# Moving the end of the RWKV output (bonus and gate) to GpSimd and halving the filler pieces of TensorE

## The chip, the cores and the metric

The kernel runs on one core of one Trainium2 chip. The metric is the device time of one execution in microseconds (us). TensorE is called PE, VectorE DVE, ScalarE ACT and GpSimd POOL.

## What is computed

Two layers of a decoder trunk over 256 tokens and 1024 channels, all in float32. One layer, cut to what matters here:

```python
p   = x @ w_in                      # 1024 -> att, 2048 gate columns, r, k, v and low-rank inputs
y_a = dsa_sparse_mqa(...)           # 8 heads, top-64 of 256 keys, softmax; then @ w_oa
# RWKV-7, 16 heads of 64; per head and step:
state = state*w_t + (state @ -kk_t) b_t^T + v_t k_t^T ;  y_t = state @ r_t
y   = (y - mu) * rsqrt(var + GN_EPS) * g_lnx + b_lnx      # per head
y   = y + sum(r*k*r_k) * v                                # the bonus
y_b = (y * g) @ w_ob                                      # g: the output gate
x   = LN(alpha*x + (g_a*y_a + g_b*y_b) @ w_out)
x   = LN(alpha*x + conv_glu_ffn(x))
```

## The kernel before

The program is written by hand, one instruction list per engine, joined by semaphores. Each layer has a front part, then the RWKV part in four rounds (`GROUPS = 4`, 256 of the 1024 channels each, so eight rounds in all; g is the round within its layer), then the output products and the feed-forward part. The functions called below are those printed at the end of this section.

**A round on PE** (`wkv(r, fill)`, L960 on). It forms Gram matrices, inverts a unit-triangular 64x64 matrix in the levels 1 to 5, and passes the state through four chunks of 64 tokens. In a level, PE makes W from X for two halves of four units (`W{lev}0`, `W{lev}1`), ACT copies each W from PSUM to SBUF (`levels`, L1447), PE makes XW from it, DVE merges that into X (L1858, a predicated copy) and transposes it to Y (L1862), and the next level needs both. Between these small, dependent products `fill(n)` runs the filler of gap n. Level `lev` has the gaps 2+2lev (after the first W half) and 3+2lev (after the first XW half), chunk c the gaps 14+3c (before its Q), 15+3c (between Q and the state/y products, which need ACT's copy of Q) and 16+3c (after them).

**The filler** is independent work: dense products of the next round's r, k, v, of the attention gates, and in the last round (g = 3) of `oa`, the attention's output weights. A weight block is 128x1024: eight 128x128 parts, each multiplied in three passes (high and low parts of the float32 weights and inputs), 24 matmuls of 256 columns. `pair_pieces` cuts a block into two pieces of 12 matmuls; `LEVEL_GAPS` and `CHUNK_GAPS` say, piece by piece, into which gap it goes; a round has 16 pieces. Other filler has fixed gaps: `OUT_GATE` (7 for g > 0), `BONUS` (9 for g > 0, which needs ACT's `yn` of the round before), `PROBS` (11, which needs DVE's normalised probabilities, the bonus product `bv`, and ACT's copy of the gate `g`), `SQUARES` (12, all rounds but the last, needs ACT's squares `kk2`), `VALUES` (13).

**Split weights.** Before a block is used, ACT casts it to its high part (`mids_up_to`, L1325) and DVE subtracts (L1733). Only two high parts are held (`NM = 2`), so the cast for block m waits until block m-2 has been used; `mid_gaps`/`mids_by` turn the gap lists into places in ACT's and DVE's order. A weight ring of `RING = 4` slots is refilled by SyncE when a slot's block is used. After the rounds, `split_blocks` take their parts from `splits_up_to` (L1377 on ACT, L1992 on DVE) out of the same ring.

**The end of y.** The y of round r is finished during round r+1: DVE centres it, ACT squares it, DVE sums the variance, POOL takes the power -1/2 (L693), DVE scales (`y_scale`, L1937), PE turns it back (in `XW2`), ACT applies scale and bias (`y_norm`, L1423), and DVE's `y_out` adds the bonus and multiplies by the gate (L1943, L1945). Only then may ACT overwrite the gate buffer with the next round's gate (L1634). The y of a layer's last round is finished after its rounds; PE turns it back before the last `oa` block (`y_back`).

**Order on ACT** in levels 2 and 3 of a round: the copies of W2, `y_norm` of the round before, `att_exp` (the softmax's exponentials, L1431), then the copies of W3 (L1447, the two halves), the gate copy (L1634), the scaled copy of the next k (L1314). **Order on DVE**: level 2, `y_out` of the round before, `att_norm` (L1977, L1981), level 3, `bonus` (L1950), the shifted add of the next k (L1724), level 4. In the last round ACT also casts the first half of the attention output (L1645) between its copies of levels 4 and 5.

## Time and profile before

| | |
|---|---|
| runs | 1119.85, 1120.96, 1121.90 us; median 1120.96 us |
| profiled execution | 1123.28 us, of which the span from first to last instruction is 1121.1 us |
| PE busy | 1084.5 us, 97% of the span |
| DVE / ACT / POOL busy | 811.3 (72%) / 569.9 (51%) / 53.5 us (5%) |
| mean granted PE clock | 0.987 of full speed |

Read it so: PE is nearly always busy, so only two things can change the time, the work on PE and the moments in which PE waits. The second layer's rounds lie at about 645 to 701, 701 to 755, 755 to 810 and 810 to 861 us from the start of the span. A row of the timeline is start, duration, engine, line, operation, output<-input, shape and count; what stands in brackets is the time for which the engine sat idle before it, and what ended that.

### The profile page before, as it was taken

What the parts mean: (1) busy time and instruction counts of PE and PEld (TensorE: products, weight loads), DVE (VectorE), ACT (ScalarE), POOL (GpSimd) and SP (SyncE); (2) the same over time, 40 slices, a digit from 0 to 9 for tenths busy, and PEclk for the clock granted to TensorE, in tenths of its full rate; (3) what the DMA queues carried; (4) which work ended last, traced back from release to release, by engine and by line L of the source; (5) the groups of instructions that cost most, each with busy time, mean ns of one, the idle gap of its engine ahead of it and who ended that gap; (6) DMA issues with size and microseconds to landing.
All of it is one profiled execution on the core that took longest, in us unless ns stands there. A gap on an engine that the chain in (4) does not pass through costs nothing. (4 is left out here: it accounts for less than half of the span.)

```text
span 1121.1 us, 31887 instructions
## 1 busy us (share of the span) xinstructions
PE 1084.5 (97%) x13568; PEld 984.3 (88%) x13568; DVE 811.3 (72%) x1483; ACT 569.9 (51%) x1008; POOL 53.5 (5%) x49
## 2 busy tenths in 40 slices
PE   8999999999999999999999999999999999999996
PEld 7878888888898999998898888888889979999985
DVE  2678787868576887774557887878775778777745
ACT  3654555555454555553246445555554446555531
POOL 0000000000000000000100000000000010000000
PEclk9999999999999999999999999999999999999999
DMA  8433222222464566665364322222215736555651
GB/s 298 158 106 123 77 89 77 88 96 87 166 229 151 188 189 188 190 203 193 138 237 142 113 93 92 86 93 71 96 60 193 227 126 225 188 189 189 205 190 57
DMA packets 45526, 165.58 MB, mean 148 GB/s; under 512 B 5169, under 2 KB 5425, under 8 KB 45137
## 3 DMA queue, kind: packets, MB, share of 16 engines
q1 hardware_dynamic: 42736, 154.03, 41.3%
q0 software_dynamic: 1504, 7.47, 2.2%
q8 instruction: 108, 1.77, 0.6%
q10 hardware_dynamic: 1152, 2.10, 0.6%
q14 instruction: 26, 0.20, 0.1%
HBM read 160.44 MB, written 3.15 MB: 146 GB/s over the span
## 5 line engine op out<-in xcount | busy, mean ns | idle before, releaser
L755 PE MATMUL ps<-x_tok_r,mid_hi 128*128 128x256 f32 x576 | 175.9, 305 | 0.5 <-DVE ring_r L1733 0.5
L757 PE MATMUL ps<-x_tok_r,ring_r 128*128 128x256 f32 x576 | 162.2, 282 | 0.0
L756 PE MATMUL ps<-yb_hi,mid_hi 128*128 128x256 f32 x576 | 162.2, 282 | 0.0
L755 PEld LDWEIGHTS ps<-x_tok_r,mid_hi 128*128 128x128 f32 x576 | 108.8, 189 | 9.0 <-issue 1.4
L1733 DVE TENSOR_TENSOR ring_r<-ring,mid_hi 128x1024 fp32r<-128x1024 f32 x80 | 96.9, 1211 | 20.6 <-ACT mid_hi L1325 20.3
L756 PEld LDWEIGHTS ps<-yb_hi,mid_hi 128*128 128x128 f32 x576 | 109.1, 189 | 0.7 <-issue 0.7
L757 PEld LDWEIGHTS ps<-x_tok_r,ring_r 128*128 128x128 f32 x576 | 109.0, 189 | 0.0
L1325 ACT CAST mid_hi<-ring 128x1024 fp32r<-128x1024 f32 x80 | 83.8, 1048 | 44.8 <-PE ps L757 35.1
L1992 DVE TENSOR_TENSOR rs_ks_r<-ring,tha_kkn_r 128x1024 fp32r<-128x1024 f32 x44 | 53.9, 1225 | 21.9 <-ACT tha_kkn_r L1377 21.9
L1992 DVE TENSOR_TENSOR w_lo<-ring,w_hi 128x1024 fp32r<-128x1024 f32 x42 | 51.5, 1225 | 23.4 <-ACT w_hi L1377 23.3
L1992 DVE TENSOR_TENSOR vs_dC_r<-ring,b_k_r 128x1024 fp32r<-128x1024 f32 x44 | 53.7, 1220 | 17.4 <-ACT b_k_r L1377 17.4
L1992 DVE TENSOR_TENSOR X_Y_r<-ring,arc_r 128x1024 fp32r<-128x1024 f32 x42 | 51.3, 1221 | 17.9 <-ACT arc_r L1377 17.9
L1377 ACT CAST tha_kkn_r<-ring 128x1024 fp32r<-128x1024 f32 x44 | 45.9, 1044 | 33.1 <-PE ps L757 33.1
L1858 DVE COPY_PREDICATED X_Y<-masks,ps 128x256 f32<-128x256 uint32 (+1 forms) x80 | 33.1, 413 | 38.1 <-PE ps L935 18.4
L1377 ACT CAST b_k_r<-ring 128x1024 fp32r<-128x1024 f32 x44 | 45.9, 1043 | 20.2 <-PE ps L757 19.8
L1377 ACT CAST arc_r<-ring 128x1024 fp32r<-128x1024 f32 x42 | 43.8, 1044 | 23.7 <-PE ps L757 19.3
L756 PE MATMUL ps<-oT_r,tha_kkn_r 128*128 128x256 f32 x192 | 54.4, 283 | 0.0
L756 PE MATMUL ps<-oT_r,arc_r 128*128 128x256 f32 x192 | 53.6, 279 | 0.0
L756 PE MATMUL ps<-oT_r,b_k_r 128*128 128x256 f32 x192 | 53.6, 279 | 0.0
L756 PE MATMUL ps<-oT_r,w_hi 128*128 128x256 f32 x192 | 53.6, 279 | 0.0
L1377 ACT CAST w_hi<-ring 128x1024 fp32r<-128x1024 f32 x42 | 43.8, 1044 | 14.8 <-PE ps L757 14.8
L755 PE MATMUL ps<-xT_r,tha_kkn_r 128*128 128x256 f32 x176 | 50.3, 286 | 0.1
(485 smaller groups left out, 3350.8 us busy)
## 6 DMA issues: line engine op xcount, KB each, us to landing
ring<-stream_dram SPq DMA_DIRECT2D x281, 512.0 KB, 3.5
lora_w<-lora_dram POOLq DMA_DIRECT2D x2, 1536.0 KB, 7.4
W_bt<-rpar_dram POOLq DMA_DIRECT2D x4, 512.0 KB, 5.2
kt_V<-rpar_dram POOLq DMA_DIRECT2D x4, 512.0 KB, 6.7
x_tok<-x_dram SPq DMA_DIRECT2D x2, 512.0 KB, 5.0
v_saved_dram<-vs_dC ACTq DMA_DIRECT2D x4, 256.0 KB, 4.2
x_tok<-x_dram SPq DMA_DIRECT2D x1, 1024.0 KB, 6.0
vf<-v_saved_dram ACTq DMA_DIRECT2D x4, 256.0 KB, 3.7
```

Of the source, the lines that this page charges most:

```text
L755: pe.matmul(dst, lh, rh, start=start, stop=False)
L756: pe.matmul(dst, lh, rl, start=False, stop=False)
L757: return pe.matmul(dst, ll, rh, start=False, stop=stop)
L1325: act.copy(mid_hi[m % NM][:, :], ring[:, n % RING, :]).then_inc(*act_mid.inc(l, m))
L1377: act.copy(w_hi[m % NS], ring[:, n % RING, :]).then_inc(*act_split.inc(l, m))
L1733: dve.tensor_tensor(rounded["ring"][:, k, :], ring[:, k, :], f32(mid_hi[m % NM][:, :]), ALU.subtract).then_inc(*dve_mid.inc(l, m))
L1858: dve.copy_predicated(out, mask, src).then_inc(*dve_wkv.inc(r, name))
L1992: dve.tensor_tensor(w_lo[m % NS], ring[:, n % RING, :], f32(w_hi[m % NS]), ALU.subtract).then_inc(*dve_split.inc(l, m))
```

## The change

1. POOL gets `y_out` for the rounds with g < 3: an addition and a multiplication of 128x512 float32, with its waits. DVE keeps it for g = 3 and loses it in six of the eight rounds. ACT's gate copy and DVE's next `bonus` now wait for POOL.
2. On ACT, `y_norm` goes from behind level 2 to behind the first W copy of level 3; `att_exp` from behind level 2 to behind level 3; the gate copy from behind level 3 to behind the first W copy of level 4.
3. On DVE, `att_norm` goes from ahead of level 3 to behind it.
4. A piece is two of the eight parts (6 matmuls) instead of four, so there are 32 pieces a round. For g = 0 the gap lists are the old ones with each entry doubled. For g = 1 and 2 one of the two halves that would be in gap 8 is in gap 9. For g = 3 the same, and one half moves forward to gap 12 and the halves behind it are spread to gap 24: the gaps 15, 18 and 21 hold 6 matmuls instead of 12, gap 24 holds 12 instead of none. With it the end of the first `oa` pair goes from gap 19 to gap 20, which moves DVE's `gated_o(0)` from chunk 2 to chunk 3 and ACT's and DVE's preparation of the last `oa` block behind chunk 2's Q (`mids_by`).

The diff, cut to its changed lines with one line around each:

```diff
@@ -81,8 +81,10 @@
...
-LEVEL_GAPS = [[1, 5, 6, 7, 9, 10]] + [[0, 1, 5, 6, 8, 10]] * (GROUPS - 1)
-CHUNK_GAPS = [[14, 15, 17, 18, 19, 20, 21, 22, 23, 24]] * (GROUPS - 1) + [[14, 15, 16, 17, 18, 19, 20, 21, 22, 23]]
+LEVEL_GAPS = ([[1, 1, 5, 5, 6, 6, 7, 7, 9, 9, 10, 10]] + [[0, 0, 1, 1, 5, 5, 6, 6, 8, 9, 10, 10]] * (GROUPS - 2)
+              + [[0, 0, 1, 1, 5, 5, 6, 6, 8, 9, 10, 10, 12]])
+CHUNK_GAPS = ([[14, 14, 15, 15, 17, 17, 18, 18, 19, 19, 20, 20, 21, 21, 22, 22, 23, 23, 24, 24]] * (GROUPS - 1)
+              + [[14, 14, 15, 16, 16, 17, 17, 18, 19, 19, 20, 20, 21, 22, 22, 23, 23, 24, 24]])
 OA_EARLY = 2
@@ -100,7 +102,7 @@
...
     return [-GAPS] * FIRST_MIDS + [GAPS * g + gap_of(g, i) for g in range(GROUPS)
-                                   for i in range(1, 4 * len(round_pairs(g)), 2)]
+                                   for i in range(3, 8 * len(round_pairs(g)), 4)]
@@ -118,7 +120,7 @@
...
-    ends = [(p, gap_of(g, 4 * i + 3)) for i, p in enumerate(round_pairs(g))]
+    ends = [(p, gap_of(g, 8 * i + 7)) for i, p in enumerate(round_pairs(g))]
     if c is None:
@@ -562,8 +564,9 @@
...
                                   for c in range(NCH)], []))
-        dve_y = by_round("dve_y", ["y", "m", "m2", "yc", "v8", "yr", "yb1", "yb"])
-        pool_y = by_round("pool_y", ["rstd"])
+        last_round = lambda r: r % GROUPS == GROUPS - 1
+        dve_y = Steps(sem("dve_y"), [["y", "m", "m2", "yc", "v8", "yr"] + ["yb1", "yb"] * last_round(r) for r in range(R)])
+        pool_y = Steps(sem("pool_y"), [["rstd"] + ["yb1", "yb"] * (not last_round(r)) for r in range(R)])
@@ -664,6 +667,17 @@
...
                 pool.tensor_tensor(rn[:, :], ssm[:, :], half[:, 0:8], ALU.pow).then_inc(*pool_prep.inc(r, "rn"))
+            def y_out(r):
+                g = r % GROUPS
+                pool.wait_ge(*act_y(r, "yn"))
+                pool.wait_ge(*dve_bv(r, "bv"))
+                pool.wait_ge(*act_g(r, "g"))
+                pool.tensor_tensor(flat(yt), flat(yt), flat(bv), ALU.add).then_inc(*pool_y.inc(r, "yb1"))
+                pool.wait_ge(*pool_y(r, "yb1"))
+                pool.tensor_tensor(flat(yb[:, GB * g:GB * g + GB, :]), flat(yt), flat(gT), ALU.mult
+                                   ).then_inc(*pool_y.inc(r, "yb"))
@@ -692,6 +706,8 @@
...
                                        ).then_inc(*pool_y.inc(r, "rstd"))
+                    if not last_round(r):
+                        y_out(r)
                 norm_rows(l, "A")
@@ -720,20 +736,20 @@
...
                             pe.wait_ge(*dve_parts(l, f"o{k0 // 4}"))
-                        for kb in range(k0, k0 + 4):
+                        for kb in range(k0, k0 + 2):
                             c = slice(kb * P, kb * P + P)
...
                         w = slot(l, *name)
-                        for kb in range(k0, k0 + 4):
+                        for kb in range(k0, k0 + 2):
                             mm = pe.matmul(dst[:, b, :], w[:, kb * P:kb * P + P], rhs[:, kb, :],
                                            start=(kb == 0), stop=(kb == KB - 1))
-                    if k0:
+                    if k0 == KB - 2:
                         mm.then_inc(slot_used, 1)
...
                 return [lambda b=b, name=name, k0=k0: piece(b, name, k0)
-                        for b, name in enumerate(pair_slots(n)) for k0 in (0, 4)]
+                        for b, name in enumerate(pair_slots(n)) for k0 in range(0, KB, 2)]
@@ -1205,7 +1221,7 @@
...
                     for b in range(2):
-                        halves["rkv", 8 * i + b] = pieces[2 * b:2 * b + 2]
+                        halves["rkv", 8 * i + b] = pieces[4 * b:4 * b + 4]
                 for n in scores_order(l):
@@ -1231,9 +1247,9 @@
...
                         p(r0)
-                    for piece in first[2 * k:2 * k + 2]:
+                    for piece in first[4 * k:4 * k + 4]:
                         piece()
-                for piece in first[10:]:
+                for piece in first[20:]:
                     piece()
@@ -1424,6 +1440,13 @@
...
+            def out_gate(r):
+                act.wait_ge(*pe_bonus(r, "zg"))
+                if r % GROUPS:
+                    act.wait_ge(*pool_y(r - 1, "yb"))
+                act.copy(gT[:, :, :], tok(7)).then_inc(*act_g.inc(r, "g"))
             def att_exp(l, g):
@@ -1445,6 +1468,10 @@
...
                     act.copy(W[:, 4 * k:4 * k + 4, 0:n], half64("W", k)[:, :, 0:n]).then_inc(*act_wkv.inc(r, f"W{lev}{k}"))
+                    if lev == 3 and k == 0 and r % GROUPS:
+                        y_norm(r - 1)
+                    if lev == 4 and k == 0:
+                        out_gate(r)
                     if lev > 1:
@@ -1459,8 +1486,6 @@
...
                     act.copy(ktV[:, :, :], unit64(5)[:, 0:(NCH - 1) * GB, :]).then_inc(*act_wkv.inc(r, "ktV"))
-                    if r % GROUPS:
-                        y_norm(r - 1)
@@ -1625,13 +1650,8 @@
...
                             levels(r, lev)
-                        if lev == 2:
+                        if lev == 3:
                             att_exp(l, g)
-                        if lev == 3:
-                            act.wait_ge(*pe_bonus(r, "zg"))
-                            if g:
-                                act.wait_ge(*dve_y(r - 1, "yb"))
-                            act.copy(gT[:, :, :], tok(7)).then_inc(*act_g.inc(r, "g"))
                         for kind, i in pairs_done(g, lev=lev - 1):
@@ -1673,7 +1693,7 @@
...
                 def yb_high(j):
-                    act.wait_ge(*dve_y(r0 + GROUPS - 2 + j, "yb"))
+                    act.wait_ge(*(dve_y if j else pool_y)(r0 + GROUPS - 2 + j, "yb"))
                     for i, n in YB_RUNS[j]:
@@ -1947,6 +1967,8 @@
...
                 dve.wait_ge(*pe_bonus(r, "bonus"))
+                if r % GROUPS:
+                    dve.wait_ge(*pool_y(r - 1, "yb1"))
                 dve.tensor_tensor(flat(bv), bank(6), flat(vs_own), ALU.mult).then_inc(*dve_bv.inc(r, "bv"))
@@ -2317,8 +2339,6 @@
...
                     for lev in range(LEVELS):
-                        if lev == 3:
-                            att_norm(l, g)
                         if lev:
@@ -2326,9 +2346,8 @@
...
                             att_masked_0(l, g)
-                        if lev == 2 and g:
-                            y_out(r - 1)
                         if lev == 3:
+                            att_norm(l, g)
                             bonus(r)
```

## Rows read from the trace of the kernel before

**Rows 1.** Waits of PE (us in total, times, longest us).

```profile
PE ps L928 <- ACT W_bt L1447: 4.1, 6, 0.7
PE ps L951 <- DVE yt L1937: 3.0, 2, 1.5
PE ps L840 <- ACT tmp L1389: 2.9, 6, 0.5
PE ps L935 <- DVE X_Y L1862: 2.9, 2, 1.5
...
PE ps L920 <- ACT Qs L1467: 0.8, 2, 0.4
```

**Rows 2.** Timeline of PE, levels 3 to 5, round g = 2 of layer 2.

```profile
771.18 0.39 PE L755 MATMUL ps<-x_tok_r,mid_hi 128*128 128x256 f32 x1
771.40 0.28 PE L756 MATMUL ps<-yb_hi,mid_hi 128*128 128x256 f32 x1
...
772.79 0.45 PE L928 MATMUL ps<-X_Y,nT_rb 32*32 32x32 f32 x32
773.93 0.45 PE L928 MATMUL ps<-W_bt,X_Y 32*32 32x32 f32 x32 [0.68 <-ACT W_bt L1447]
...
778.71 0.33 PE L896 MATMUL ps<-const,scratch 128*128 128x128 f32 x1
...
780.72 1.02 PE L840 MATMUL ps<-const,tmp 128*128 128x2 f32 x8 [0.49 <-ACT tmp L1389]
```

**Rows 3.** Timeline of ACT over the same stretch.

```profile
770.96 1.02 ACT L1423 ACTIVATE yt<-ps,cpar 128x256 f32<-128x256 f32 x2 [0.34 <-PE ps L951]
771.87 0.51 ACT L1431 ACTIVATE scratch<-scratch,small 128x256 f32<-128x256 f32 x1
...
773.63 0.41 ACT L1447 COPY W_bt<-ps 128x128 f32<-128x128 f32 x2
774.56 0.59 ACT L1634 COPY gT<-ps 128x512 f32<-128x512 f32 x1 [0.53 <-DVE yb L1945]
...
779.67 0.90 ACT L1389 ACTIVATE tmp<-rs_ks,cpar 128x256 f32<-128x256 f32 x2
```

**Rows 4.** Timeline of DVE over the same stretch.

```profile
771.97 1.18 DVE L1733 TENSOR_TENSOR ring_r<-ring,mid_hi 128x1024 fp32r<-128x1024 f32 x1
773.07 0.68 DVE L1943 TENSOR_TENSOR yt<-yt,bv 128x512 f32<-128x512 f32 x1
...
774.60 1.01 DVE L1981 TENSOR_SCALAR scratch<-scratch,small 128x256 f32<-128x256 f32 x4
...
777.18 0.65 DVE L1950 TENSOR_TENSOR bv<-ps,vs_dC 128x512 f32<-128x512 f32 x1
777.75 0.85 DVE L1724 SCALAR_TENSOR_TENSOR rs_ks<-ps,cpar,rs_ks 128x255 f32<-128x255 f32 x2
778.85 0.45 DVE L1858 COPY_PREDICATED X_Y<-masks,ps 128x256 f32<-128x256 uint32 x1 [0.24 <-PE ps L928]
```

**Rows 5.** Timeline of ACT in the last round of layer 2.

```profile
834.69 1.06 ACT L1645 CAST o_hi<-oT 128x1024 fp32r<-128x1024 f32 x1
835.63 0.28 ACT L1447 COPY W_bt<-ps 128x128 f32<-128x128 f32 x1
...
854.28 0.97 ACT L1474 COPY yt<-ps 64x384 f32<-64x384 f32 x2
...
863.31 1.05 ACT L1377 CAST arc_r<-ring 128x1024 fp32r<-128x1024 f32 x1 [1.55 <-DMA ring<-stream_dram]
```

**Rows 6.** Timeline of PE in the last round, at its level 5.

```profile
836.01 0.22 PE L935 MATMUL ps<-X_Y,nT_rb 32*32 32x32 f32 x2 [1.46 <-DVE X_Y L1862]
```

**Rows 7.** Timeline of POOL: a memset, and its power with and without DVE's L1733 beside it.

```profile
0.81 0.53 POOL L670 MEMSET kiT<- 128x512 f32 x1
...
765.27 2.55 POOL L693 TENSOR_TENSOR g<-g,half 128x8 f32<-128x8 f32 x1 [32.12 <-DVE g L1933]
...
867.55 1.64 POOL L693 TENSOR_TENSOR g<-g,half 128x8 f32<-128x8 f32 x1 [45.25 <-DVE g L1933]
```

## What the change will do to the time, predicted before it was run

> **What bounds the kernel now.** I read the page's busy shares first: PE is busy for 97% of the span, so a gain can only come out of PE's waits, and a loss only out of new ones. Then the table of PE's waits [rows 1]: five kinds lie in the rounds. In each of the six rounds with g > 0 the first XW of level 3 waits 0.68 us for ACT's copy (L928, 4.1 us in all); in six rounds PE waits 0.49 us for ACT's squares (L840, 2.9 us); in both last rounds it waits 1.45 us in level 5 (L935, 2.9 us), 0.39 us for the last copy of Q (L920, 0.8 us) and 1.5 us for DVE's scaled y (L951, 3.0 us). Then the timelines of one middle round say why [rows 2 to 4]. Of the W half made by 771.24 ACT takes the copy only at 773.63, because `y_norm` (1.02 us) and the exponentials (from 771.87 on, 1.76 us) stand ahead of it [rows 3]; PE, ready about 0.39 us after 772.79, starts at 773.93 [rows 2]. DVE then does the bonus and gate of y from 773.07 and the normalisation from 774.39 to 775.61 before it merges level 3 [rows 4].
>
> **The level-3 wait (parts 2 and 4).** With the W copy first, ACT can copy at 771.3 and do `y_norm` after it, to 772.6. Gap 8 shrinks from 12 matmuls to 6. The 12 take 1.61 us (771.18 to 772.79): 0.22 to the second matmul, about 0.12 each after that, and the hand-over [rows 2]. A lone piece of 6 then costs 0.9 us, and each extra switch between small products and filler about 0.2. The second W half starts at 772.1, the first XW at 772.5, without a wait: 1.4 us earlier than now. The other 6 matmuls (0.9) go to gap 9 ahead of the bonus product, which finds `yn` done; with its 1.06 us (774.31 to 775.37) the second XW half starts at 774.8 and not at 775.37. ACT meanwhile copies the second W half at 772.8, does the exponentials to 774.6 and the scaled k to 775.4 (0.85 as L1724), all ahead of PE's next W half. DVE has L1733 until 773.15 as now, merges the first half of level 3 at once (now at 775.52), the second at 775.3, so level 4 starts at 775.2: 0.8 us earlier than now.
>
> **DVE's order (parts 1 and 3).** Taking 0.68 + 0.69 us off DVE is worth nothing by itself, since DVE isn't the bound; it makes the room for moving the normalisation. That now stands behind level 3: after its second transpose (776.3) come 1.2 us of normalisation, 0.65 of the bonus and 0.85 of the shifted add, so DVE reaches level 4's merge at 779.0 [rows 4]. Queued behind it: the probabilities (now at 778.71 on PE) need normalisation and bonus, done at 778.1, and PE would be there at 777.9: 0.15 us of new wait. Level 5's first W half needs the merge and could start at 779.4 against 779.8. ACT's squares need the shifted add (778.9) and take 0.90, so PE's next wait ends at about 779.9 against 780.72 [rows 2, 3]. **A middle round gains 0.8 us**, four of them 3.2.
>
> **The first round of a layer (g = 0)** has no y of a round before, so it has no 0.68 us wait, but the normalisation still moves behind level 3. By the same DVE durations its merge of level 4 is about 1 us later, PE waits 0.4 us ahead of the probabilities and as much ahead of level 5, and the 0.49 us wait for the squares takes most of it in. **Loss 0.2 us each**, 0.4.
>
> **POOL's two operations.** The trace shows no 128x512 operation of two inputs on POOL. The nearest in size is the memset of 128x512, 0.53 us; the nearest in kind are its powers of 128x8, 1.64 us [rows 7]. Below 0.53 each it can't be, as each writes as much. From above, three such streams one after the other would be 1.6 us; a power is far dearer per element than an addition and I take no slope from it. I take 1.3 us, since two inputs and one output can partly overlap. When do they run? `yn` is done at 772.6, but DVE's L1733, with two inputs in SBUF, runs to 773.15. The power took 2.55 us where L1733 ran beside it and 1.64 where it didn't, and ended 1.50 us after L1733's end (766.32) [rows 7]: POOL's reading waits for such an operation. So POOL starts at 773.15 and ends at 775.8; ACT wants the gate buffer at 775.9, PE the new gate at 777.9. POOL's time is hidden up to about 2.1 us an operation (773.15 to 777.9, less 0.59 for the gate copy [rows 3]). In that stretch DVE has only merges (one SBUF input and the mask) and transposes; the normalisation starts at 776.3.
>
> The Trainium skill weighs on both. Its page "GPSIMD Engine Reference", section 3.1, gives 4497 ns for an addition of 2048 float32 on GpSimd and calls VectorE about twice as fast; scaled to 512 elements that is an estimate of 1.2 us, which would leave the sum as it is. Its page "SBUF — State Buffer", section "Who interferes with whom", says that a VectorE operation with two SBUF inputs and a GpSimd operation that reads SBUF block each other for the whole instruction, whoever starts first. By that rule, the trace agrees (2.55 against 1.64 us), but it shows only the order in which VectorE came first; the other order is a rival below.
>
> **The last round (g = 3).** The 0.68 us goes as above, the second switch costs part of it, and the probabilities wait 0.15: 0.55 us earlier at that point. The 1.45 us wait is put down to DVE's L1862, but that was long done; PE starts at 836.01, right when ACT's W copy (835.63, 0.28) ends, which stands behind the 1.06 us cast L1645 [rows 5, 6]. So that copy stays where it is relative to the probabilities; the wait is filled with 6 matmuls of gap 12 (0.9), whose block is ready, and 0.5 is left. This doesn't shorten the way to that point but takes 0.7 us of filler off the chunks, for 0.2 of a switch. Gap 24's 12 matmuls cover the copy of Q: 0.39 gone. A new wait: the last `oa` block (gap 23) may be cast only once block 5, now ending in gap 20, is used, so ACT casts it behind chunk 2's Q copy and the y copies (0.97 [rows 5]); 1.05 for the cast and 1.2 for DVE put its parts 4.05 us after that Q's start, and PE comes there after 3.7: 0.35 us of new wait. Up to the end of the chunks: -0.55 - 0.7 + 0.2 - 0.4 + 0.35 = -1.1 us. Behind them y is on the path. Now it is summed about 2.2 us after PE's last product, since ACT and DVE split a block first; with gap 24 between Q and that product this falls to about 1.1. But the fourth split waits for its ring slot (a wait of 1.55 us for the DMA, cast at 863.31 [rows 5]), and that slot, freed at gap 24 and not 23, lands 0.8 us later relative to the end; ACT squares y only behind it. I reckon 0.65 us of the 1.5 gone and 0.85 left. **A last round gains 1.75 us**, two of them 3.5.
>
> **No cost** I give to the finer pieces by themselves: each border inside a gap only adds a wait that is long satisfied, in PE's queue ahead of the engine. There are some 180 more borders; at 10 ns each, less than a tenth of a step, they would cost 1.8 us, which the range takes in.
>
> **Sum.** -3.2 - 3.5 + 0.4 = -6.3 us. The profiled execution took 1123.28 us, which makes 1117.0; the median of the runs is 2.3 us below it, so the median becomes **1114.7 us**.
>
> **Rivals.**
> 1. DVE becomes the bound of the levels. If its chain behind level 3 ends 0.6 us later than I reckon (an extra wait for the exponentials or for POOL), PE, which has 0.1 us to spare there, pays: middle rounds 0.2 of gain each, first rounds 0.8 of loss, last rounds 1.2 of gain: -0.8 + 1.6 - 2.4 = -1.6, so 1119.4 us. For it: DVE merges already come last there now. Against: all its durations are rows.
> 2. POOL in front: while one of its operations reads, DVE's predicated copies wait for it too. The merge at 773.15 can wait 1.3 us without harm, that at 775.3 would be 0.4 late, and all of the chain behind it: 0.4 x 6 less gain, 1117.1 us. That is what the page's rule of whoever comes first would make of it if the mask counts as a second SBUF input.
> 3. **Slower.** POOL's operations take over 2.1 us each; ACT then stands at the gate copy, with the W copies, the next cast and the squares queued behind it. At 3 us each every one of six rounds loses about 2 us against the forecast: 1114.7 + 12 = 1126.7 us. For it: a power of only 8 columns takes 1.64. Against: the memset.
> 4. The waits go and no new ones come: middle 1.1, last 3.2 of gain each: -4.4 - 6.4 = -10.8, so 1110.2 us.
>
> **Chances.** Forecast 0.55 (1112 to 1117), rival 1 0.15, rival 2 0.12, rival 3 0.08, rival 4 0.10. A measurement of this kernel tells about 0.2%, 2.2 us, from no change, so faster means under 1118.7. Rival 1 is split over the border, mostly to no change. Faster 0.81, within 0.2% 0.11, slower 0.08. The range leaves out rival 3 and the far half of rival 4, and takes in rival 1: 1110.8 to 1119.8.
>
> **What would show it.** Right: in the after profile L928's 0.68 us waits are gone in all six rounds; POOL has twelve operations of 1.1 to 1.6 us that start when an L1733 ends; ACT's gate copy doesn't wait for POOL; PE waits up to 0.2 us at the probabilities (0.4 in the first rounds) and still at L840; the wait of level 5 in the last round is 0.5, that for the last `oa` block 0.3 to 0.4, for the scaled y 0.8 to 0.9. Wrong: ACT waits for POOL's product, DVE's merges of level 3 start only when a POOL operation ends, or back-to-back filler pieces show a step at each border.

## The result, and the profile after

The changed kernel took **1109.85 us** (median of 6 runs, 1108.5 to 1111.69) against 1120.6 us (6 runs, 1119.85 to 1121.9): a ratio of 0.9905, 95% interval 0.9892 to 0.9917. It is faster by 10.8 us, where 6.3 were forecast; the forecast of 1114.7 is 4.9 us too high and the time lies 1 us below the low end of the range. The profiled execution took 1109.16 us, with a span of 1107.3 us and a mean granted TensorE clock of 0.993; before it was 1123.28 us, 1121.1 us and 0.987.

PE's waits in the rounds after, in the columns of [rows 1]:

```profile
PE ps L961 <- DVE Zs L1916: 1.6, 2, 0.8
...
PE ps L912 <- issue: 1.5, 7, 0.2
PE ps L967 <- DVE yt L1957: 1.3, 2, 0.8
PE ps L856 <- ACT tmp L1405: 1.2, 5, 0.2
PE ps L771 <- DVE ring_r L1753: 1.0, 3, 0.5
PE ps L951 <- issue: 1.0, 2, 0.5
PE ps L944 <- issue: 0.9, 1, 0.9
```

The level-3 wait (L928, 4.1 us) is gone from the table, the wait for the squares went from 2.9 to 1.2 us (L856), level 5 of the last round from 2.9 to 1.0 (L951), the copy of Q from 0.8 to nothing, the scaled y from 3.0 to 1.3 (L967). New are the probabilities (L912), one product of chunk 3 (L961, 0.79 us in each layer), two waits of 0.29 us within L771's row, and a pause of 0.91 us at L944 that no engine and no DMA of the program released.

The middle round g = 2 of layer 2 on PE, where [rows 2] showed 0.68 and 0.49 us:

```profile
764.30 0.48 PE L944 MATMUL ps<-W_bt,X_Y 32*32 32x32 f32 x32
...
769.73 0.30 PE L912 MATMUL ps<-const,scratch 128*128 128x128 f32 x1 [0.21 <-issue]
...
771.49 1.03 PE L856 MATMUL ps<-const,tmp 128*128 128x2 f32 x8 [0.24 <-ACT tmp L1405]
```

ACT in the same stretch, beside [rows 3]:

```profile
763.27 0.27 ACT L1470 COPY W_bt<-ps 128x128 f32<-128x128 f32 x1 [0.74 <-PE ps L944]
763.43 1.03 ACT L1439 ACTIVATE yt<-ps,cpar 128x256 f32<-128x256 f32 x2
...
767.64 0.59 ACT L1448 COPY gT<-ps 128x512 f32<-128x512 f32 x1
```

POOL's two new operations:

```profile
764.53 1.67 POOL L677 TENSOR_TENSOR yt<-yt,bv 128x512 f32<-128x512 f32 x1 [4.72 <-ACT yt L1439]
766.28 1.27 POOL L679 TENSOR_TENSOR yb<-yt,gT 128x512 f32<-128x512 f32 x1
```

And DVE, beside [rows 4]:

```profile
763.88 1.18 DVE L1753 TENSOR_TENSOR ring_r<-ring,mid_hi 128x1024 fp32r<-128x1024 f32 x1
...
768.02 1.01 DVE L2003 TENSOR_SCALAR scratch<-scratch,small 128x256 f32<-128x256 f32 x4
```

The W copy (763.27) now stands ahead of `y_norm`, and PE's first XW (764.30) starts without a wait. POOL's addition begins while DVE's L1753 still runs, takes 1.67 us for it and ends 1.14 us after it; the product behind it takes 1.27. ACT's gate copy (767.64) doesn't wait for POOL, but only just: POOL ends at 767.55 and ACT's own W copy ahead of it at 767.56. The normalisation (768.02) stands behind level 3, and PE waits 0.21 us for what follows from it.

**What the list of waits doesn't show** is the rest of the gain. The view by stretches gives the granted clock (the number behind POOL's busy time). Three middle rounds of before (g = 2 of layer 1, g = 1 and 2 of layer 2; columns: stretch, its length, busy time and instructions of PE, PE's weight loads, DVE, ACT, POOL, clock, DMA share, GB/s):

```profile
201.30:253.80 52.50, 50.84 (x1124) 45.16 (x1123) 41.61 (x83) 29.57 (x66) 4.18 (x2) 1.00 0.27 87
701.50:756.00 54.50, 52.75 (x1125) 46.88 (x1126) 43.55 (x85) 30.50 (x68) 4.18 (x2) 0.97 0.25 85
756.00:810.40 54.40, 52.73 (x1121) 46.79 (x1122) 43.46 (x85) 30.73 (x68) 4.19 (x2) 0.97 0.26 85
```

The same rounds after:

```profile
197.60:249.00 51.40, 50.56 (x1123) 45.09 (x1122) 40.12 (x81) 29.68 (x66) 7.11 (x4) 1.00 0.29 90
694.20:747.90 53.70, 52.55 (x1121) 46.87 (x1121) 42.28 (x83) 30.64 (x68) 7.14 (x4) 0.97 0.28 86
747.90:799.80 51.90, 50.97 (x1121) 45.42 (x1122) 42.10 (x83) 31.05 (x68) 7.14 (x4) 1.00 0.28 88
```

Before, both rounds of layer 2 stand at 0.97; after, one of them does. A finer cut of the last of the three rounds of before shows that this is one stretch of 3.4 us at half speed, the lower of the clock's two levels (1.2 and 2.4 GHz):

```profile
778.00:781.90 3.90, 3.41 (x154) 3.08 (x157) 3.32 (x7) 2.87 (x6) 0.00 (x0) 1.00 0.45 139
781.90:785.30 3.40, 3.40 (x53) 3.11 (x41) 0.47 (x2) 0.48 (x2) 0.00 (x0) 0.50 0.00 0
```

It begins 1.2 us behind the start of PE's squares at 780.72 [rows 2], which had waited 0.49 us, and PE had waited 0.68 us seven microseconds earlier. In it the pairs of value products are 0.43 us apart:

```profile
782.70 0.63 PE L907 MATMUL ps<-scratch,p_tok 128*128 128x128 f32 x2
783.13 0.64 PE L908 MATMUL ps<-scratch,p_tok 128*128 128x128 f32 x2
```

The profile of before has five such stretches in its rounds: three begin 1.1 to 2.1 us behind the start of the squares' products, in three of the six rounds that have them, and two begin 0.8 and 0.5 us behind the end of the 1.46 us wait of the last rounds, in both of them. The profile of after has one, 3.2 us behind the 0.91 us pause. Set against rounds without one (g = 2 of layer 1: 52.48 us against 54.05 for g = 1, from the start of one round's Gram products to the next one's), a stretch costs 1.57 us.

### The profile page after: what moved, and what is told of

Read it like the earlier page. It is cut to its first block and busy times, and to the rows that moved or that the text cites. A ratio compares the mean times of both kernels' runs of the same rounds, so it can differ in the third digit from the quotient of the medians.

```text
span 1107.3 us, 31915 instructions
## 1 busy us (share of the span) xinstructions
PE 1077.9 (97%) x13568; PEld 979.3 (88%) x13568; DVE 802.8 (72%) x1471; ACT 570.7 (52%) x1008; POOL 72.2 (7%) x61
## 5 line engine op out<-in xcount | busy, mean ns | idle before, releaser
L771 PE MATMUL ps<-x_tok_r,mid_hi 128*128 128x256 f32 x576 | 176.5, 306 | 0.5 <-DVE ring_r L1753 0.5
L771 PEld LDWEIGHTS ps<-x_tok_r,mid_hi 128*128 128x128 f32 x576 | 108.6, 189 | 9.3 <-issue 1.4
L1753 DVE TENSOR_TENSOR ring_r<-ring,mid_hi 128x1024 fp32r<-128x1024 f32 x80 | 96.8, 1211 | 19.3 <-ACT mid_hi L1341 19.1
L1470 ACT COPY W_bt<-ps 128x128 f32<-128x128 f32 (+1 forms) x80 | 24.7, 309 | 51.1 <-PE ps L930 22.6
```

The lines of the kernel that those rows point to most:

```text
L771: pe.matmul(dst, lh, rh, start=start, stop=False)
L1470: act.copy(W[:, 4 * k:4 * k + 4, 0:n], half64("W", k)[:, :, 0:n]).then_inc(*act_wkv.inc(r, f"W{lev}{k}"))
L1753: dve.tensor_tensor(rounded["ring"][:, k, :], ring[:, k, :], f32(mid_hi[m % NM][:, :]), ALU.subtract).then_inc(*dve_mid.inc(l, m))
```

## Experiments

Each run below was compared with its own runs of the kernel before, on another chip in part; so medians of different comparisons are set side by side with their ratios to before. "Half-clock time" is 2 x (1 - mean granted clock) x time, a mean over a kernel's runs; it contains a stretch of about 7 us at the program's end and up to two of 3.4 us behind layer norms, which all kernels here have more or less alike.

### The changed kernel again

> The changed kernel once more, as the anchor of this comparison. Every theory: 1108.5 to 1111.7 us, ratio about 0.990. What is read from it is how the granted PE clock of its runs stands beside the time.

1109.98 us (6 runs), ratio 0.9908 (0.9884 to 0.9932) to 19 runs of before. Half-clock time is 14.4 us, before 23.1. Over the 65 runs of before that all comparisons hold, time goes with half-clock time (correlation 0.82): the third with the least (16.3 us) took 1118.8 us on average, the third with the most (29.6 us) 1123.3. The slope is 0.32 us per us; a stretch in a round costs 1.57 us for 3.41, 0.46 per us. So the clock alone is worth an estimated 8.7 x 0.32 = 2.8 to 8.7 x 0.46 = 4.0 us of the result. This run's profile has one stretch in its rounds too, but at another place: at 770.5, behind waits of only 0.21 and 0.24 us. So waits as short as these don't rule a stretch out. Whether the change brought that about, and by which wait, the next runs ask.

### The kernel before with its waits filled by unused products

In three kernels PE multiplies 64x64 blocks whose results are overwritten, in this order below: ahead of the squares' products, in the last round ahead of level 5, and ahead of level 3's first XW.

```diff
+            def spare(dst, n):
+                for i in range(n):
+                    per_head(dst[:, i % 8, :], nT, nT[:, i % 8, :], i % 8)
...
+                    spare(unit64(4), 7)
...
+                            if g == GROUPS - 1:
+                                spare(unit64(4), 22)
...
+                        if lev == 3 and k == 0 and g:
+                            pe.wait_ge(*act_wkv(r, "akV"))
+                            spare(unit64(4), 10)
```

With 7, 22 and 10 pairs, as shown:

> The kernel before, with spare 64x64 products on PE inside three of its waits: ten pairs (about 0.6 us) ahead of the first XW of level 3 in the rounds with g > 0, seven pairs ahead of the products that need ACT's squares, 22 pairs (about 1.25 us) ahead of the last W half of level 5 in the last rounds. Their results are not used. Nothing arrives earlier than before. Theory A (the part of the gain that my sum lacks is PE's clock, which fell to half in or just behind rounds with such waits): the half-clock stretches in the rounds go, each worth about 1.5 us, so 1113 to 1118 us. Theory B (the waits cost only their own length, the rest of the gain has another source): 1120.6 to 1122 us, the clock as before.

1126.71 us, ratio 1.0059 (1.0037 to 1.0081). Both theories missed the time, because a pair took 0.13 us and the products overran the waits by about 1 us in a middle round (7 x 0.13 for 0.49 and 10 x 0.13 for 0.68). But the half-clock time fell to 12.4 us, with no stretch in any round. So it was run again with 3, 10 and 4:

> The spare products again, now short enough to end inside the waits: four pairs (0.13 us each, as the larger run showed) at the first XW of level 3, three ahead of the squares' products, ten at level 5 of the last rounds. Nothing arrives earlier and PE's own work starts when it did before. Their results are not used. Theory A (PE's half-clock stretches come with the waits): the mean granted clock rises from 0.990 towards 0.995 and the time falls by 2 to 5 us, to 1115.5 to 1118.5. Theory B (the waits cost only their own length): 1120.3 us within 1 us.

1119.66 us, ratio 0.9989 (0.9971 to 1.0006), half-clock time 12.2 us. Round g = 1 of layer 1 fell from 54.05 to 52.53 us. The clock did what theory A said, and the time stayed within theory B's range. This kernel's profile has pauses of 0.4 to 1.7 us, 4.0 us in three at one line (1.53, 1.66 and 0.82), which no engine and no DMA of the program released:

```profile
727.95 0.18 PE L941 MATMUL ps<-X_Y,W_bt 32*32 32x32 f32 x1 [1.66 <-issue]
```

**Where these pauses come from** the DMA records of the traces suggest. The page lists a queue of the kind "instruction" (q8): 108 packets of 16 KB in the kernel before, about 5 us apart in the rounds, and 109 to 112 in the three kernels here, whose edits add instructions to PE alone. Over all profiles here there are 24 pauses of PE of 0.35 us or more that the trace puts down to nothing, not counting that at level 5 of the last rounds. Every one of them ends 1.2 to 1.6 us after such a packet has ended (1.31 us for the 0.91 us pause, 1.25, 1.48 and 1.38 us for these three); the pause of 0.5 us at level 5, where PE waits for ACT's W copy, ends 2.2 to 5.1 us after one (13 of them). That points to PE waiting for its own instructions to be loaded. No run changes the loading, so it isn't shown.

Then with 3 and 10, and none at level 3, whose 0.68 us wait stays:

> The kernel before, with unused 64x64 matmuls (their results are overwritten) in the waits for the squares' products and for the last round's level 5, and none in the 0.69 us wait of level 3. Theory A (the waits outside level 3 bring the half-clock stretches in the rounds): half-clock time falls from 23 to 24 us to 12 to 15 us though level 3 still waits, mean clock 0.994, and the time is 1117 to 1119.5. Theory B (it is the sum of the short waits of a round, level 3's among them): mean clock stays at 0.989 to 0.991 with stretches in two or more rounds, and the time is 1120.5 to 1122.

**1116.82 us, ratio 0.9963 (0.9946 to 0.998)**, mean clock 0.9963, half-clock time 8.2 us: theory A, and beyond its figures (1117 to 1119.5 us, 12 to 15 us). Level 3 and the scaled y wait as before:

```profile
PE ps L934 <- ACT W_bt L1455: 3.4, 5, 0.7
PE ps L957 <- DVE yt L1945: 3.0, 2, 1.5
```

Yet its rounds g = 1 and 2 of layer 2 take 52.9 us, not 54.5, at full clock:

```profile
699.40:752.30 52.90, 51.66 (x1133) 45.91 (x1134) 43.52 (x85) 30.36 (x68) 4.18 (x2) 1.00 0.27 88
752.30:805.20 52.90, 51.68 (x1133) 45.95 (x1133) 43.56 (x85) 30.79 (x68) 4.18 (x2) 1.00 0.26 86
```

The squares' products (776.88) now start without a wait, and the pairs of value products are 0.22 us apart, not 0.43:

```profile
776.88 1.05 PE L846 MATMUL ps<-const,tmp 128*128 128x2 f32 x8
...
778.57 0.39 PE L913 MATMUL ps<-scratch,p_tok 128*128 128x128 f32 x2
778.79 0.39 PE L914 MATMUL ps<-scratch,p_tok 128*128 128x128 f32 x2
```

No useful work was taken away or moved here. 15.4 us less at half clock gave 4.8 us: 0.31 per us. This shows that short waits of 0.49 and 1.46 us are enough to bring the half-clock stretches, and what they cost. In how many rounds a wait brings one isn't fixed: the squares' waits did in three of six.

### Does the level-3 wait matter to the clock?

In the changed kernel ACT makes the first W copy of level 3 six times over, so that the wait comes back:

```diff
+                    if lev == 3 and k == 0 and r % GROUPS:
+                        for i in range(5):
+                            act.copy(W[:, 4 * k:4 * k + 4, 0:n], half64("W", k)[:, :, 0:n])...
...
```

> The changed kernel with the level-3 wait put back: ACT makes the first W copy of level 3 six times over in the rounds with g > 0 (0.27 us each, one after the other), so PE waits about 0.7 us for it again, six times. By length alone: 6 x 0.7 to 6 x 1.1 (what is queued behind it on ACT, y_norm and the rest, is late too) = 4.2 to 6.6 us, 1114.1 to 1116.5. Theory A adds the clock: mean clock back from 0.994 to 0.990 to 0.992 and 2 to 4 us more, 1116.5 to 1120. Theory B: 1114 to 1116.5, clock 0.994.

```profile
PE ps L946 <- ACT W_bt L1476: 3.5, 6, 0.6
```

1114.2 us, ratio 0.9935 (0.9915 to 0.9955), 4.2 us more than the changed kernel by the medians and 3.0 by the ratios, for 3.5 us of waits: theory B. Its half-clock time is 14.1 us, against 14.4. So this wait costs about its length, and no clock that six runs can show. They can't exclude a little: the half-clock times of single runs spread from 9 to 20 us, and the profile has two stretches in its rounds (from 223.4 and from 721.8 us, granted clock 0.50), where each of the two profiles of the changed kernel has one. Both begin 8.6 us behind a level-3 wait of 0.59 us and 1.4 us behind the start of the squares' products. The kernel with 3 and 10 pairs shows it better: it keeps six waits of 0.68 us at level 3, and its profile has no stretch in any round.

### GpSimd's part

VectorE adds the bonus and multiplies the gate again, behind level 3; all else stays:

```diff
-                    if not last_round(r):
-                        y_out(r)
...
                         if lev == 3:
+                            if g:
+                                y_out(r - 1)
                             att_norm(l, g)
```

> The changed kernel, but VectorE and not GpSimd adds the bonus to y and multiplies the output gate, behind its work of level 3 and ahead of the normalisation. The splits on VectorE, the finer pieces and the last round's order stay. If GpSimd's two operations are what pays: VectorE's chain is 1.2 to 1.4 us longer in each middle and last round, the wait at the probabilities grows from 0.2 to 1.2 or more, and the time is 1115 to 1119. If VectorE had that much slack, the wait at the probabilities stays under 0.5 us and the time is 1110 to 1111.5.

**1122.88 us, ratio 1.002 (0.9999 to 1.0041)**: the whole gain is gone, more than expected (1115 to 1119). DVE's chain behind level 3 is 1.3 us longer:

```profile
779.09 0.65 DVE L1961 TENSOR_TENSOR yt<-yt,bv 128x512 f32<-128x512 f32 x1
779.77 0.69 DVE L1963 TENSOR_TENSOR yb<-yt,gT 128x512 f32<-128x512 f32 x1
...
780.59 1.01 DVE L1999 TENSOR_SCALAR scratch<-scratch,small 128x256 f32<-128x256 f32 x4
```

PE pays it at the probabilities:

```profile
PE ps L910 <- DVE bv L1968: 7.7, 5, 1.5
```

That is 8.6 us (0.9 stands in another row) where the changed kernel has 1.5. The other 5 to 6 of the 13 us go with the clock: half-clock time is 26.5 us. The cut of that round shows where, about 3 us behind the end of the 1.54 us wait (782.30):

```profile
785.40:788.80 3.40, 3.40 (x40) 3.09 (x31) 0.54 (x2) 0.61 (x2) 0.00 (x0) 0.52 0.00 0
```

12.1 us more at half clock are 3.9 to 5.6 us by the two prices above. So the waits that the operations on GpSimd remove cost their length (7.1 us) and 0.55 to 0.8 of it again. This is one order of the two on VectorE: in the kernel before they stood behind level 2, and the multiplication could also come behind what PE needs for the probabilities. No run tried another order, so how much GpSimd is worth against the best one isn't known.

### How much room GpSimd has

One more product of 128x512 on GpSimd, six times, and three more:

```diff
+                for i in range(1):
+                    pool.tensor_tensor(flat(yb[...]), flat(yt), flat(gT), ALU.mult)...
...
```

> The changed kernel with one more GpSimd product of 128x512 of the same kind behind its two, six times in the program. GpSimd then reads for 3.8 to 4.2 us behind the layer norm of y. Theory A (there is slack behind the two operations, the third lies beside single-port work of VectorE): under 1 us in all, 1109.5 to 1111. Theory B (the third holds VectorE's per-partition multiplications, or the first of them, for up to 1.2 us, and TensorE waits for them at the probabilities or level 3): 0.7 to 1.2 us six times, 1114 to 1118.

> The changed kernel with three more 128x512 products on POOL ahead of its two, in the six rounds (their result is overwritten). This is my rival 3 by the length of five operations, about 6.3 us and not 2.5. PE wants the gate 4.4 us after POOL starts, so about 2 us come late: ACT stands at the gate copy, PE at the probabilities, six times. If POOL's time is hidden up to there and then counts in full: 6 x 2 to 6 x 2.8 = 12 to 17 us, 1122 to 1127 us. If DVE's operations with two SBUF inputs are also held, more than 1127.

One more: 1117.16 us, ratio 0.9957 (0.9933 to 0.9982), theory B. Three more: 1141.94 us, ratio 1.0168 (1.0146 to 1.019), above the 1122 to 1127 reckoned for the gate's lateness alone, with PE's waits at the probabilities up to 3.0 us and 62 us at half clock. The extra product comes first (769.61, 1.71 us, as it meets DVE's split). With one more, the last two of POOL's operations, and DVE beside them:

```profile
771.40 1.27 POOL L683 TENSOR_TENSOR yt<-yt,bv 128x512 f32<-128x512 f32 x1
772.75 1.29 POOL L685 TENSOR_TENSOR yb<-yt,gT 128x512 f32<-128x512 f32 x1
```

```profile
772.08 0.45 DVE L1884 COPY_PREDICATED X_Y<-masks,ps 128x256 f32<-128x256 uint32 x1 [1.05 <-PE ps L950]
...
773.10 1.74 DVE L2009 TENSOR_SCALAR scratch<-scratch,small 128x256 f32<-128x256 f32 x4
```

The four multiplications per partition (L2009) took 1.74 us instead of 1.01, and ended 0.8 us behind POOL's last (774.04). The predicated copy at 772.08 took its usual 0.45 in the middle of POOL's reading. ACT's gate copy waited for POOL too, six times (8.4 us in all):

```profile
774.12 0.59 ACT L1454 COPY gT<-ps 128x512 f32<-128x512 f32 x1 [1.49 <-POOL yb L685]
```

But it was done at 774.71, and the bonus product behind the multiplications, which the probabilities also need, at 775.43. With three more the two end nearly together, at 795.80 and 796.00. POOL's last product and the multiplications are then:

```profile
793.86 1.26 POOL L685 TENSOR_TENSOR yb<-yt,gT 128x512 f32<-128x512 f32 x1
```

```profile
791.59 3.82 DVE L2009 TENSOR_SCALAR scratch<-scratch,small 128x256 f32<-128x256 f32 x4
```

3.82 us for 1.01, until POOL is through at 795.12. So GpSimd's reading holds a VectorE instruction that has one tensor from SBUF and one value per partition, and doesn't hold the predicated copies. The Trainium skill's page "SBUF — State Buffer", section "Who interferes with whom", says that `tensor_scalar` can enter a mode that takes both ports and then contends with GpSimd, whoever comes first winning; the trace agrees, with 3.82 against 1.01 us.

### The finer pieces alone, and everything but them

The kernel before with the finer pieces and their gaps alone:

```diff
-LEVEL_GAPS = [[1, 5, 6, 7, 9, 10]] + [[0, 1, 5, 6, 8, 10]] * (GROUPS - 1)
+LEVEL_GAPS = ([[1, 1, 5, 5, 6, 6, 7, 7, 9, 9, 10, 10]] + ...
...
-                        for kb in range(k0, k0 + 4):
+                        for kb in range(k0, k0 + 2):
```

> The kernel before with part 4 alone (pieces of 6 matmuls and the new gap lists). ACT's late W copy stays, and gap 8 now hides 0.7 us less of it: level 3's wait grows from 0.68 to about 1.4 us and gap 9's half then pays for it, so the middle rounds lose 0.1 to 0.2 each. The last rounds gain 1 to 1.3 each from gaps 12 and 24. Theory A: long waits stay, so half-clock stretches stay: 1118 to 1121 us. Theory B (finer pieces are themselves what gave the missing 4 us): 1114 to 1116 us.

1123.65 us, ratio 1.0017 (0.9996 to 1.0038), above both theories. With less filler ahead of it, the level-3 wait doubles to 1.4 us and eats what the last round gains:

```profile
PE ps L930 <- ACT W_bt L1449: 8.1, 6, 1.4
```

Its half-clock time is 22.7 us, that of before (23.1), though the waits of level 5 in the last rounds, 0.56 us now, have no stretch behind them in its profile. Whether the longer level-3 waits bring stretches in the middle rounds in their place, this run doesn't tell.

The changed kernel with the old pieces:

> The changed kernel with the old pieces and gap lists, so parts 1 to 3 alone. Level 3's wait goes (0.7 each in six rounds), less what the later normalisation costs; the last rounds keep the 1.45, 0.39 and 1.5 us waits. By the waits alone -0.8 x 4 - 0.7 x 2 + 0.4 = -4.2: 1116.4 us. Theory A adds a gain where half-clock stretches go with the waits of the middle rounds, but the last rounds' waits keep theirs: 1112 to 1115 us. Theory B: 1116 to 1117 us.

1111.83 us, ratio 0.9912 (0.9885 to 0.9939), 0.2 us below theory A's range and 2 us above the changed kernel, a difference that the two intervals don't separate. So parts 1 to 3 alone are worth nearly the whole gain. Its full-clock middle rounds are as short as with the new pieces (51.43 against 51.40 us), so the pieces bring nothing there, and their borders cost nothing.

### The last round's lists

The changed kernel with finer pieces, but in the last round in the old gaps:

```diff
-               + [[0, 0, 1, 1, 5, 5, 6, 6, 8, 9, 10, 10, 12]])
+               + [[0, 0, 1, 1, 5, 5, 6, 6, 8, 9, 10, 10]])
...
-               + [[14, 14, 15, 16, 16, 17, 17, 18, 19, 19, 20, 20, 21, 22, 22, 23, 23, 24, 24]])
+               + [[14, 14, 15, 15, 16, 16, 17, 17, 18, 18, 19, 19, 20, 20, 21, 21, 22, 22, 23, 23]])
```

Other than expected, one half stays in gap 9 and doesn't go back to gap 8.

> The changed kernel with the last round's gap lists as before (each entry doubled; gaps 8, 12 and 24 as they were). The waits of 1.45, 0.39 and 1.5 us come back, those of 0.29 and 0.79 us in chunks 2 and 3 go. By the waits and switches alone 1.0 to 1.3 us a layer: 1112 to 1112.6 us. With clock stretches behind the 1.45 us wait up to 1.5 us more a layer: 1112.5 to 1115.5.

1112.61 us, ratio 0.9921 (0.9904 to 0.9938), 2.7 us above the changed kernel by the medians and 1.5 by the ratios, which the intervals don't separate. The two long waits of the last round are back nearly whole, and so are the 0.8 us for the copy of Q:

```profile
PE ps L951 <- DVE X_Y L1882: 2.8, 2, 1.4
PE ps L967 <- DVE yt L1957: 2.6, 2, 1.3
```

The two stretches in the rounds of this profile begin at 273.7 and 823.2 us, 1.0 and 0.15 us behind the ends of the two level-5 waits, of which this is the first:

```profile
272.67 0.22 PE L951 MATMUL ps<-X_Y,nT_rb 32*32 32x32 f32 x2 [1.41 <-DVE X_Y L1882]
```

The same holds in the two other profiles that have this wait: of its six occurrences (1.46 us before, 1.41 here and in the changed kernel with the old pieces) every one has a stretch that begins within 1.2 us of its end. Cut to 0.5 us, in both profiles of the changed kernel, it has none.

### A better version

In chunk 3 DVE has three splits of 1.2 us in a row ahead of the Z that PE waits for:

```profile
841.78 1.23 DVE L1753 TENSOR_TENSOR ring_r<-ring,mid_hi 128x1024 fp32r<-128x1024 f32 x1 [0.28 <-ACT mid_hi L1341]
842.92 1.22 DVE L2014 TENSOR_TENSOR rs_ks_r<-ring,tha_kkn_r 128x1024 fp32r<-128x1024 f32 x1
844.06 1.22 DVE L2014 TENSOR_TENSOR vs_dC_r<-ring,b_k_r 128x1024 fp32r<-128x1024 f32 x1
845.20 0.28 DVE L1916 TENSOR_TENSOR Zs<-ps,sq 128x128 f32<-128x128 f32 x1
```

```profile
845.54 0.27 PE L961 MATMUL ps<-kt_V,ak_rk 64*64 64x64 f32 x2 [0.79 <-DVE Zs L1916]
```

The last two stood ahead of Z in the kernel before too (856.56 and 857.69 there), and PE didn't wait. New is the first, the split of the last `oa` block, which ran in chunk 2 before (852.70 there) and now stands behind chunk 2's Q. In the changed kernel with the last round's old lists there is no wait for Z.

So the small splits are spread, and the first round, which has no y behind it, keeps the normalisation and the exponentials where they were:

```diff
-                             splits_up_to(l, c)
+                             splits_up_to(l, 2 * c - 3)
...
-                        if lev == 3:
+                        if lev == (3 if g else 2):
                             att_exp(l, g)
...
+                        if lev == 3 and not g:
+                            att_norm(l, g)
```

> The changed kernel with two orders mended: in the first round of a layer VectorE normalises and ScalarE takes the exponentials where they did before the change, and in the last round VectorE's small splits are spread so that one and not two stand ahead of the product that the matmuls of Z wait for. Theory (the new waits come from these two orders alone): the wait for Z of 0.79 us in each layer falls to 0.2 or less, the first rounds lose 0.1 us each, TensorE's half-clock time stays that of the changed kernel, and the time is 1107.5 to 1109. Rival (the next wait takes its place: whatever Z had hidden comes at the scaled y or at the layer norm): the wait for Z falls and the time stays within 0.5 us of the changed kernel, 1109.5 to 1110.5.

The wait for Z is gone; one split stands ahead of Z and PE runs on:

```profile
839.09 1.22 DVE L2014 TENSOR_TENSOR rs_ks_r<-ring,tha_kkn_r 128x1024 fp32r<-128x1024 f32 x1
840.23 0.28 DVE L1916 TENSOR_TENSOR Zs<-ps,sq 128x128 f32<-128x128 f32 x1
```

```profile
840.84 0.27 PE L961 MATMUL ps<-kt_V,ak_rk 64*64 64x64 f32 x2
```

1108.53 us (6 runs, 1104.36 to 1111.12), ratio 0.9894 (0.9866 to 0.9923). The last rounds, up to the transposes of y, are 1.2 and 0.9 us shorter than in the changed kernel; the first rounds gained nothing, as the squares' wait (0.49 us again, from 0.24) took it back. The two medians are 1.3 us apart, within both intervals: the removed wait is shown by the trace, the smaller time is not shown by the times.

## Why the prediction fell short

**The step that failed** stands in its first sentence: "a gain can only come out of PE's waits". The section ahead of it says the same: only PE's work and PE's waits could change the time. The sum took PE's work as fixed at its durations in the trace. But the 97% of busy time held five stretches at half clock, and the changed waits decided how many. The clock was in the profile (0.987, and 0.97 in three of four rounds of layer 2), and no term, rival or bound was made of it. By the runs it is worth 8.7 x 0.32 to 0.46, 2.8 to 4.0 us. The forecast with this gives 1110.7 to 1111.9 for the 1109.85 measured; the waits gave 0.8 us more than reckoned (below), which makes 1109.9 to 1111.1. That waits bring such stretches, and that taking them out pays, the filled waits show; that it is the change's own shorter waits that made them rarer follows from it and from 14.4 against 23.1 us, and is strongest for level 5 of the last rounds.

**The sum of the waits was right in size**, with errors that cancel, so its nearness is in part luck. In rounds without a half-clock stretch (for before g = 2 of layer 1, and in its place the kernel with filled late waits for layer 2 and the last rounds):

| part | forecast | measured |
|---|---|---|
| middle round | -0.8, four of them | 52.48 to 51.40 = -1.08; 52.93 to 51.88 = -1.05 |
| last round, to the transposes of y | -1.75 each | 59.11 to 58.03 = -1.08; 59.12 to 57.29 = -1.83 |
| first round | +0.2 each | +0.07, +0.03 |
| sum | -6.3 | -4.3 - 2.9 + 0.1 = -7.1 |

The profiled spans differ by 13.8 us: 7.1 less the new 0.9 pause, four fewer stretches of 1.57, and 1.1 us ahead of the first round, 0.9 of it a wait for a DMA in the profile of before alone, which isn't the change's doing.

- **Level 3 (right).** The six waits are gone. The middle round gained 1.07 us where 0.8 was reckoned, and the squares' wait halved, from 0.49 to 0.24.
- **Probabilities.** 0.15 forecast, 0.21 measured; in the first rounds 0.21 and not 0.4, for a loss of 0.05 and not 0.2.
- **GpSimd's price (right), its room (wrong).** 1.3 us taken, 1.27 measured, and 1.14 behind DVE's split. But 2.1 us an operation could not have been hidden: DVE's normalisation starts 0.47 us after POOL ends (767.55, 768.02). With one more product POOL reads until 3.9 us behind DVE's split, within the 4.2 reckoned for two, and the time grew by 7.2 us by the medians, 5.5 by the ratios. The step that missed it counted POOL's room only up to the gate that PE wants. POOL's reading holds DVE's multiplications before that, and what hangs on them came last, 0.7 us behind the gate copy.
- **Last round.** 0.5 at level 5 and 0.29 for the last `oa` block stand as forecast (0.5, 0.35). The scaled y waits 0.78 and 0.48 us, not 0.85. The wait of 0.79 us for Z in each layer was not foreseen: moving the last `oa` block's preparation behind chunk 2's Q put its split on DVE ahead of two that already stood ahead of Z, and the prediction priced that move for PE's `oa` block alone and never read DVE's order of splits and Z.
- **Finer pieces at no cost (right):** middle rounds take 51.40 us with them and 51.43 without. In the last round they bring 1.5 to 2.7 us by the two runs above, not clear of the runs' spread, and alone they are worth nothing, as the level-3 wait eats them.

**The rivals.** Rival 1 (DVE late) is what the kernel becomes with the two operations back on DVE. Rival 2's mechanism exists, but for the multiplications per partition and not for the predicated copies, and here it just doesn't meet them. Rival 3 (slower) is what three more operations make of it (ratio 1.0168), with ACT standing at the gate copy for up to 4.2 us as it said; one more takes about half of the gain. Rival 4's time (1110.2) is nearly the measured one, for another reason than it gave: new waits did come.

## What to carry to other kernels

Read the granted clock by stretches before pricing a change to PE's waits: a wait of half a microsecond among small matmuls can cost its length and then half as much again or more in slowed work behind it, and filling it with useless products can pay, if they fit into the wait. When work is handed to GpSimd, look for VectorE's next instruction with one SBUF tensor and a per-partition scalar, and take the time until it as the room too, not only the time until somebody wants the result. With two SBUF inputs VectorE held GpSimd here (1.67 for 1.27 us); the other order no run shows. When pieces move to other gaps, follow also the other engines' work that moves with them: one split more in a row stood ahead of a product that PE needed.

## What the hardware showed

- **Short waits bring the half clock; not every one does.** Filling waits of 0.49 us (six) and 1.46 us (two) took away 15.4 us at 1.2 GHz, though waits of 0.68 us were left in level 3. With GpSimd's part on VectorE, four of the six waits of 0.9 to 1.5 us at the probabilities had a stretch behind them. Of the waits of 1.41 to 1.46 us at level 5, in three kernels, all six had one. Six waits of 0.59 us at level 3 left the mean half-clock time where it was (14.1 against 14.4 us), though two of them had a stretch 8.6 us behind them. And in one profile of the changed kernel a stretch came behind waits of 0.21 and 0.24 us alone. The Trainium skill's page "TensorE: Matmul & The Clock Gate", section "A second HAM failure mode: psum-queue depth-cycling", tells of a kernel whose PE idles briefly but often enough between groups of matmuls that the clock swings between its levels; the stretches here agree, 0.50 in 3.4 us. Why level 3's wait brings little or nothing no run here shows.
- **PE's instruction supply.** Pauses of 0.4 to 1.7 us at lines of the small products were released by no engine and no DMA of the program: 0.91 us in the changed kernel (0.44 in its second profile), 4.0 us in three in the kernel before with 3, 10 and 4 unused pairs, about as much as its clock gave back. A half-clock stretch followed the 0.91 and the 1.66 us one, and none the 1.53 and the 0.82. All 24 such pauses of 0.35 us or more end 1.2 to 1.6 us after a 16 KB packet of the instruction queue, so the loading of PE's instructions is the likely cause; what would avoid it stays open.
- **A GpSimd product of 128x512 float32** takes 1.26 to 1.29 us alone, of two SBUF inputs and one output, and an addition the same (1.26 and 1.27 us).
- **GpSimd's reading and VectorE's instructions.** Beside it four multiplications per partition, 1.01 us alone, took 1.74 and 3.82 us; predicated copies kept their 0.45 us.
